# Attention heads of a hybrid diffusion step: values and probabilities turned by VectorE, partial sums folded by accumulating DMAs

**Profiler page.** How to read it: one execution, slowest core, us unless ns; L and a number is a source line. 1 busy time by engine, 2 the same in 40 slices (tenths; PEclk the granted TensorE clock), 3 DMA queues, 4 the chain that set the end, 5 groups by cost and what they waited for, 6 DMA issues and landing times.

```text
span 2594.3 us, 40295 instructions
## 1 busy us (share of the span) xinstructions
PE 2541.8 (98%) x14678; PEld 2488.9 (96%) x14678; DVE 1813.9 (70%) x2843; ACT 952.3 (37%) x1248; POOL 1017.3 (39%) x648
## 2 busy tenths in 40 slices
PE   6999999999999999999999999999999999999997
PEld 3699999999999999999999999999999999999997
DVE  2367777777777777777642389999999999474223
ACT  1233333333333333334322264433333333463223
POOL 0022222211221122222344476666666666573444
PEclk7999999999999999999999999999999999999998
DMA  9885555555655555554344433334443334563332
GB/s 390 324 230 174 191 182 183 181 179 183 202 194 193 171 189 173 194 178 164 132 140 139 142 125 128 129 130 134 133 137 129 129 135 136 170 211 128 124 129 90
DMA packets 129645, 436.10 MB, mean 168 GB/s; under 512 B 16240, under 2 KB 26736, under 8 KB 129536
## 3 DMA queue, kind: packets, MB, share of 16 engines
q1 hardware_dynamic: 114912, 409.23, 46.3%
q0 software_dynamic: 5408, 12.81, 2.0%
q10 hardware_dynamic: 9216, 12.59, 1.5%
HBM read 423.03 MB, written 15.18 MB: 169 GB/s over the span
## 4 chain that ended last, share of the span: by engine, by line
PE 91%; DVE 3%; DMA 3%; ACT 1%; issue 1%; POOL 1%; SPq 0%; ACTq 0%; DVEq 0%; POOLq 0%
PE bank L504 29%; PE bank L506 29%; PE bank L505 29%; DMA map<-in_w_ada_dram 3%; DVE w_lo L400 1%; DVE o_lo L1144 1%; PE bank L614 1%; PE bank L520 1%; PE bank L596 0%; ACT w_hi L732 0%; PE bank L605 0%; POOL o L1517 0%; DVE x L1292 0%; DVE o L1160 0%; PE bank L597 0%
## 5 line engine op out<-in xcount | busy, mean ns | idle before, releaser
L504 PE MATMUL bank<-h_hi,w_hi 128*128 128x384 f32 x3543 | 1194.7, 337 | 2.3 <-DVE h_lo L982 2.3
L506 PE MATMUL bank<-h_hi,w_lo 128*128 128x384 f32 x3543 | 1185.3, 335 | 0.0
L505 PE MATMUL bank<-h_lo,w_hi 128*128 128x384 f32 x3543 | 1184.8, 334 | 0.0
L732 ACT ACTIVATE w_hi<-raw 128x1024 fp32r<-128x1024 f32 x572 | 593.1, 1057 | 786.5 <-PE bank L506 688.7
L400 POOL TENSOR_TENSOR w_lo<-raw,w_hi 128x1024 fp32r<-128x1024 f32 x247 | 602.9, 2458 | 556.8 <-ACT w_hi L732 554.6
L400 DVE TENSOR_TENSOR w_lo<-raw,w_hi 128x1024 fp32r<-128x1024 f32 x325 | 430.3, 1337 | 374.1 <-ACT w_hi L732 358.4
L504 PEld LDWEIGHTS bank<-h_hi,w_hi 128*128 128x128 f32 x3543 | 665.8, 188 | 20.0 <-issue 15.5
L505 PEld LDWEIGHTS bank<-h_lo,w_hi 128*128 128x128 f32 x3543 | 666.0, 188 | 0.7
L506 PEld LDWEIGHTS bank<-h_hi,w_lo 128*128 128x128 f32 x3543 | 665.7, 188 | 0.0
L1368 DVE SCALAR_TENSOR_TENSOR bank<-up,cw,bank 128x399 f32<-128x399 f32 x896 | 487.0, 627 | 0.0
L504 PE MATMUL bank<-o_hi,w_hi 128*128 128x384 f32 x1024 | 344.2, 336 | 6.2 <-DVE o_lo L1144 6.2
(11 more groups left out here) (188 smaller groups left out, 1599.6 us busy)
## 6 DMA issues: line engine op xcount, KB each, us to landing
raw<-in_w_in_even_dram SPq DMA_DIRECT2D x256, 512.0 KB, 4.1
raw<-in_w_in_odd_dram SPq DMA_DIRECT2D x192, 512.0 KB, 3.3
raw<-in_w_ada_dram SPq DMA_DIRECT2D x120, 512.0 KB, 4.2
map<-in_w_ada_dram SPq DMA_DIRECT2D x64, 512.0 KB, 12.8
raw<-in_w_out_even_dram SPq DMA_DIRECT2D x64, 512.0 KB, 3.4
raw<-in_w_out_odd_dram SPq DMA_DIRECT2D x64, 512.0 KB, 3.3
gates<-sg ACTq DMA_DIRECT2D x32, 192.0 KB, 2.3
lg<-gates ACTq DMA_DIRECT2D x32, 192.0 KB, 3.6
```

Of the source, the lines that this page charges most:

```text
L504: pe.matmul(out, w_hi[slot][:, t, :], hi[:, kk, :], start=(kk == 0), stop=False)
L505: pe.matmul(out, w_hi[slot][:, t, :], lo[:, kk, :], start=False, stop=False)
L506: mm = pe.matmul(out, w_lo[slot][:, t, :], hi[:, kk, :], start=False, stop=last)
L732: act.activation(w_hi[mine][:], raw[slot][:], ACT.Copy).then_inc(hi_ready, 1)
```

**Starting point.**

| what | value |
|---|---|
| device time, median of 3 runs | 2597.96 us (2593.33 to 2600.02) |
| the profiled execution | 2596.08 us, its span 2594.3 us |
| busy over the span | TensorE 98%, VectorE 70%, ScalarE 37%, GpSimd 39% |
| busy from 700 to 800 us (heads) | TensorE 100.00, VectorE 74.06, ScalarE 38.89, GpSimd 21.49 us |
| granted TensorE clock, 700 to 800 us | 1.00 of full speed |
| chain that ended last | TensorE 91%, VectorE 3%, DMA 3% |

**Task.**

```python
q, k, v, ga, bg, cg, xin, gb = split(h @ w_in, 8)          # h 384 x 2048, w_in 2048 x 16384
# per head: context queries see context keys; latent queries see latent window + 128 cached keys
p   = softmax(concat([q @ k_win * scale + bias, q @ k_cache * scale]))
o_a = (p_win @ v_win + p_cache @ v_cache) * silu(ga)
o_b = silu(gb) * bg * dwconv3(cg * xin)
out = concat([o_a, o_b]) @ w_out                            # then gate, residual, layernorm
# per layer: shift, scale, gate = split(silu(cond) @ w_ada + b_ada, 3)
```

**Change tried.** The ten transposes of TensorE in a head are gone, with ScalarE's copies after them. VectorE writes `vk` straight from the PSUM bank of the values and `probT` from `prob`, each by 16 transposes of 32-partition blocks (three blocks of 32 x 32 each for the values, seven for the probabilities). On VectorE the attention's scores and maximum now stand ahead of the low halves of strip BG and ahead of the short convolution, and the turning of the folded sums moves from the middle of the softmax to the end of the head. GpSimd's copies and additions for the fold become two DMAs that accumulate within `part`. The stores of new keys and values now also wait for the keys' eviction. `probT` is ordered by query tile first, so the last matmuls read it with a step of three.

The diff, without declarations:

```diff
@@ -577,12 +577,8 @@
                         slab(EVEN, i, k, h_hi, h_lo)
                     strip(CG_)
 
-                evicted(pe, EVEN, i, V_)
                 evicted(pe, EVEN, i, K_)
                 pe.wait_ge(head_done, i + 1)
-                for j in range(3):
-                    ins = pe.transpose(bank[B_V][:, j * P:(j + 1) * P], vT[:, j * P:(j + 1) * P], eye)
-                ins.then_inc(att_T, 1)
                 if first:
                     slab(FIRST, 0, 2 * BG_, h_hi, h_lo, None, SLAB_K // 2, SLAB_K)
                     evicted(pe, FIRST, 0, XIN_)
@@ -598,20 +594,13 @@
                 pe.matmul(bank[B_MISC][:, 0:P], qT[:, 0:TC], kT[:, 0:TC], start=True, stop=True).then_inc(att_S, 1)
                 for k in range(2 * BG_ + first, 2 * BG_ + 3):
                     slab(EVEN, i, k, h_hi, h_lo)
-                pe.wait_ge(p_ready, i + 1)
-                for j in range(3):
-                    for qt in range(2):
-                        n = 2 * j + qt
-                        pe.transpose(bank[B_S0 + n // 4][:, n % 4 * P:(n % 4 + 1) * P],
-                                     prob[:, qt * 3 * P + j * P:qt * 3 * P + (j + 1) * P], eye)
-                pe.transpose(bank[B_S1][:, 2 * P:3 * P], prob[:, 6 * P:7 * P], eye).then_inc(att_PT, 1)
                 slab(EVEN, i, 2 * BG_ + 3, h_hi, h_lo)
 
-                pe.wait_ge(pt_ready, 2 * i + 2)
+                pe.wait_ge(pt_ready, i + 1)
                 pe.wait_ge(vk_ready, i + 1)
                 pe.matmul(bank[B_V][:, 0:TC], vk[:, 0, :], probT[:, 6, :], start=True, stop=True)
                 for j, v in enumerate((vk[:, 1, :], vk[:, 2, :], cv[:])):
-                    mm = pe.matmul(bank[B_V][:, TC:T], v, probT[:, 2 * j:2 * j + 2, :].rearrange("p a b -> p (a b)"),
+                    mm = pe.matmul(bank[B_V][:, TC:T].rearrange("p (a b) -> p a b", a=2), v, probT[:, j:j + 4:3, :],
                                    start=(j == 0), stop=(j == 2))
                 mm.then_inc(att_O, 1)
 
@@ -760,7 +749,6 @@
                     split_high(EVEN, i, 1)
                     split_high(EVEN, i, 2)
                     split_high(EVEN, i, 3)
-                strip_out(V_, vT[:], ACT.Copy)
                 if first:
                     high_half(FIRST, 0, 13)
                 act.wait_ge(kt_free, i + 1)
@@ -774,9 +762,6 @@
                 strip_out(CG_, o[:, ds(i + HEADS, 1), :], ACT.Copy)
                 if first:
                     split_high(FIRST, 0, 7)
-                act.wait_ge(att_T, i + 1)
-                act.wait_ge(kt_free, i + 1)
-                act.activation(vk[:].rearrange("p a b -> p (a b)"), bank[B_V][:, 0:3 * P], ACT.Copy).then_inc(vk_ready, 1)
                 if not first:
                     split_high(EVEN, i, 6)
                     split_high(EVEN, i, 7)
@@ -791,11 +776,6 @@
                     ins = act.activation(p, p, ACT.Copy, scale=stat[:, 3, n:n + 1])
                 ins.then_inc(p_ready, 1)
                 split_high(FIRST if first else EVEN, i, 8)
-                act.wait_ge(att_PT, i + 1)
-                act.activation(probT[:, 0:4, :].rearrange("p a b -> p (a b)"), bank[B_S0][:], ACT.Copy)\
-                   .then_inc(pt_ready, 1)
-                act.activation(probT[:, 4:7, :], bank[B_S1][:, 0:3 * P].rearrange("p (a b) -> p a b", a=3),
-                               ACT.Copy).then_inc(pt_ready, 1)
             even_head(0, True)
             with act.Fori(1, EVEN.bodies) as i:
                 even_head(i, False)
@@ -1063,9 +1043,13 @@
                         for k in {0: (0, 1, 2, 3), 2: (8, 9)}.get(j, ()):
                             low_half(dve, FIRST, 0, k)
                     low_half(dve, FIRST, 0, 12)
+                    turn_values(i, FIRST)
                     low_half(dve, FIRST, 0, 13)
                 else:
-                    for n in range(5):
+                    for n in range(3):
+                        strip_ahead(n)
+                    turn_values(i, EVEN)
+                    for n in range(3, 5):
                         strip_ahead(n)
                     strip_ahead(XIN_)
 
@@ -1077,17 +1061,6 @@
                 ins = dve.tensor_tensor(cx[:, 2 + TC:2 + T], xin[:, TC:T], mix[:, TC:T], ALU.mult)
                 ins.then_inc(bank_free[XIN_ % RING], 1)
                 evicted(dve, EVEN, i, XIN_)
-                strip_ahead(BG_)
-                for tap in range(3):
-                    wt = par_of("short_w")[:, ds(i + tap * KD, 1)]
-                    for a, b, z in ((0, TC, 0), (TC, T, 1)):
-                        src, dst = cx[:, a + z + tap:b + z + tap], mix[:, a:b]
-                        if tap == 0:
-                            ins = dve.tensor_scalar(dst, src, wt, None, ALU.mult)
-                        else:
-                            ins = dve.scalar_tensor_tensor(dst, src, wt, dst, ALU.mult, ALU.add)
-                    step(ins)
-
                 dve.wait_ge(att_S, i + 1)
                 dve.wait_ge(bias_ready, i + 1)
                 for qt, b in ((0, B_S0), (1, B_S1)):
@@ -1099,15 +1072,38 @@
                 dve.tensor_reduce(stat[:, 2, 0:2], prob[:, 0:6 * P].rearrange("p (a b) -> p a b", a=2), AX_X, ALU.max)
                 step(dve.tensor_reduce(stat[:, 2, 2:3], prob[:, 6 * P:7 * P], AX_X, ALU.max))
                 dve.tensor_scalar(stat[:, 0, :], stat[:, 2, :], -1.0, None, ALU.mult).then_inc(max_ready, 1)
+                strip_ahead(BG_)
                 dve.wait_ge(exp_ready, 3 * i + 3)
                 dve.reciprocal(stat[:, 3, :], stat[:, 1, :]).then_inc(recip_ready, 1)
-                if not first:
-                    turn_folded(i)
+                for tap in range(3):
+                    wt = par_of("short_w")[:, ds(i + tap * KD, 1)]
+                    for a, b, z in ((0, TC, 0), (TC, T, 1)):
+                        src, dst = cx[:, a + z + tap:b + z + tap], mix[:, a:b]
+                        if tap == 0:
+                            ins = dve.tensor_scalar(dst, src, wt, None, ALU.mult)
+                        else:
+                            ins = dve.scalar_tensor_tensor(dst, src, wt, dst, ALU.mult, ALU.add)
+                    step(ins)
+                turn_probabilities(i)
                 dve.wait_ge(slab_used, EVEN.used(i, BG_))
                 ins = dve.tensor_tensor(mix, mix, STRIP[BG_ % RING][:, 0:T], ALU.mult)
                 ins.then_inc(bank_free[BG_ % RING], 1)
                 evicted(dve, EVEN, i, BG_)
                 strip_ahead(GB_)
+                if not first:
+                    turn_folded(i)
+
+            def turn_values(i, ph):
+
+                dve.wait_ge(slab_used, ph.used(i, V_))
+                dve.wait_ge(kt_free, i + 1)
+                values = STRIP[V_ % RING][:, 0:T].rearrange("p (a b) -> p a b", b=P)
+                for c in range(0, P, 32):
+                    for t in range(0, P, 32):
+                        ins = dve.transpose(vk[t:t + 32, :, c:c + 32], values[c:c + 32, :, t:t + 32])
+                ins.then_inc(vk_ready, 1)
+                dve.wait_ge(vk_ready, i + 1)
+                dve.sem_inc(bank_free[V_ % RING], 1)
 
             def head_out(i):
 
@@ -1120,9 +1116,18 @@
                 evicted(dve, EVEN, i, GA_)
                 dve.tensor_tensor(head, head, bank[B_V][:, 0:T], ALU.mult).then_inc(head_done, 1)
 
+            def turn_probabilities(i):
+
+                dve.wait_ge(p_ready, i + 1)
+                tiles = prob[:].rearrange("p (n k) -> p n k", k=P)
+                for k in range(0, P, 32):
+                    for q in range(0, P, 32):
+                        ins = dve.transpose(probT[k:k + 32, :, q:q + 32], tiles[q:q + 32, :, k:k + 32])
+                ins.then_inc(pt_ready, 1)
+
             def turn_folded(i):
 
-                dve.wait_ge(part_folded, i)
+                dve.wait_ge(part_folded, 32 * i)
                 dve.transpose(folded[0:32, :], part[0:32].rearrange("p c n -> p (c n)")).then_inc(fold_turned, 1)
                 dve.wait_ge(fold_turned, 2 * i - 1)
                 dve.tensor_reduce(fold_sum[0:32, :], folded[0:32, :].rearrange("p (a b) -> p a b", b=32), AX_X, ALU.add)\
@@ -1452,23 +1457,18 @@
             def fold_partials(i):
 
                 pool.wait_ge(ada_used, EVEN.a(i, PARTS - 1) + 1 + RING)
-                pool.wait_ge(bias_ready, i + 1)
                 pool.sem_inc(fold_go, 1)
-                rows = part[:].rearrange("p c n -> p (c n)")
                 for n, half in enumerate((64, 32)):
-                    done = 3 * (i - 1) + 2 * n
-                    pool.tensor_copy(folded[0:half, :], rows[half:2 * half, :]).then_inc(fold_step, 1)
-                    pool.wait_ge(fold_step, done + 1)
-                    ins = pool.tensor_tensor(rows[0:half, :], rows[0:half, :], folded[0:half, :], ALU.add)
+                    pool.dma_start(part[0:half], part[half:2 * half], accum_op=ALU.add).then_inc(part_folded, 16)
                     if n == 0:
-                        ins.then_inc(fold_step, 1)
```

(13 more changed lines are left out.)

**Estimate beforehand.** The prediction took TensorE to bound the heads, busy throughout at full clock while other engines have slack. From 2598 us it took 17.6 us for transposes and added 2 us, giving 2583 us, range 2576 to 2595 us.

**After the run.** Faster: a run takes 0.53% less time than it did.

The kernel after the change takes 2582.56 us (median of 5 runs, 2579.62 to 2583.71), the kernel before 2593.61 us in the 5 runs it is compared with. The ratio is 0.9947 with a 95% interval of 0.9936 to 0.9957, some 14 us on the 2596.34 us that were the median of 19 further runs of the kernel before; the two medians of five alone lie 11 us apart. The profiled execution took 2579.62 us, its span 2578.1 us.

The account below looks back on a forecast made before the run.

Parts of the forecast that it names:

- The price of a transpose: Attention heads, TensorE: each of ten transposes removed saves 0.11 us, 1.1 us a head, 17.6 us in 16 heads.
- The transposes on VectorE: Heads, VectorE: 2.7 us for values, 4.9 us for probabilities a head, fitting its slack with nearly 4 us left.
- GpSimd's fold: Heads, GpSimd: the fold was off the path and stays off it as DMAs; no time was counted for it.
- The turning of the sums ahead of the projection: After the last head, VectorE: about 3 us of turning ahead of operand splits costs TensorE about 2 us once.

**Why the prediction was right.**

**The main cause.** The kernel is faster because TensorE, the engine that sets the pace of the attention heads, has ten transposes a head less to run. Measured between two executions of the operation that reads a head's last strip (ScalarE's gate), an undisturbed head went from 70.77 to 69.67 us. With ten transposes put back on TensorE, their results unused and all else of the change kept, the head was 70.77 us again and the kernel took 2598.37 us, 1.0009 of the time before, where the change had brought it to 0.9947: a difference of 0.0062, or 16 us.

**The price of a transpose, right.** The prediction took it from the distance of two matmuls around a group of three (0.68 us less two plain steps of 0.17 us) and not from the record of 0.27 us: 0.11 us each, 1.1 us a head, 17.6 us in 16 heads. Each undisturbed head got 1.10 us shorter. By the records the sum would have been 43 us (160 x 0.27 us), three times what came.

**The transposes on VectorE, hidden as forecast, but mis-sized.** The prediction held that VectorE has room for both groups of transposes without making TensorE wait. The estimates were 4.9 us for the 16 pieces of the probabilities and 2.7 us for those of the values; they took 6.65 and 4.67 us. The two sizes (224 and 96 elements a partition, 0.416 and 0.292 us a piece) give 0.97 ns an element and about 0.2 us fixed for each piece, where the two estimates (0.17 and 0.31 us a piece) come to about 0.07 us fixed. So 2.4 us were left ahead of the matmul that reads the probabilities, not nearly 4 us. The first head was on the wrong side, with one wait of 1.3 us. In the others TensorE did not wait for them, since the scores now come first: with VectorE's old order alone put back (low halves and convolution ahead of the scores) the kernel took 2634.46 us, 1.0148 of the time before, with a wait of TensorE for the probabilities in each head. Without that order the change doesn't pay, and the prediction passed over it in half a sentence. The Trainium skill ("VectorE: DVE Perf Modes", section "Rules for kernel authors") sends a 128 x 128 transpose to TensorE where a result in PSUM will do, and to VectorE only one of 32 x 32; by that rule three and seven 128 x 128 tiles would stay on TensorE, with a copy behind them. The measured 0.9947 decides for VectorE here, because it had room and TensorE had none.

**GpSimd's fold, called off the path: this step missed.** The prediction said that GpSimd's copies and additions for the fold cost nothing. With only the fold made by accumulating DMAs in the kernel before, the time was 2593.26 us, 0.9987 (0.9977 to 0.9996). GpSimd's additions held up the two low halves (the subtractions that split a weight slab) which VectorE makes ahead of the softmax (4.30 us for the two in the last head, 2.36 us without the additions), the softmax came late by that, and six heads grew by 3.3 us in all, the first of them by 1.9 us. The term was worth about 3 us and was set at nothing. It hardly showed in the sum, since after the change 2.0 us are lost in the heads in its place, all of them between the first two gates (a wait of 1.3 us for the probabilities, one of 0.8 us for a low half).

**The turning of the sums ahead of the projection, about 2 us, right in size.** The prediction charged 2 us once, because behind the last head VectorE turns the folded sums before it splits the output projection's operands. From the last gate to the end the profiled execution took 2.2 us longer (1380.3 against 1378.1 us), all of it ahead of the projection's first residual addition (63.6 against 61.4 us; 1316.7 us behind it in both). That is one execution of each kernel, where whole runs of one kernel differ by 4 us and more. The picture was too simple: TensorE did wait 2.96 us for the first split, but a later wait for splits of the same operands shrank from 3.16 to 1.67 us, and the granted clock fell behind one of these waits in either kernel. With the last turning moved behind the first splits the time was 2581.43 us (0.9938, 0.992 to 0.9955), not told apart, and most of the loss had only moved, to a wait of 2.72 us for a low half and one of 2.62 us for later splits.

So 2583 us was forecast (the terms 2598 - 17.6 + 2 make 2582.4 us) and 2582.56 us measured; against the noise (the kernel before ran from 2590.84 to 2600.02 us) the closeness of the two is luck. The sum began at 2598 us, the median of three runs, where 19 further ones gave 2596.34 us, and it left out both the 3 us of the fold and the 2.0 us lost in the heads. As a difference, 15 us were forecast and 11 to 14 us came, by the runs of the kernel before that one takes.

**What to carry to other kernels.**

Price an instruction of a pipelined engine by how far it pushes the next one's start, not by its record: that gave 1.1 us a head instead of 2.7 us. Work may be moved to an engine with slack, but look at the deadline of what is moved and not at the busy share: in the heads before the change VectorE was idle over a quarter of the time (busy for 74.06 of 100 us), yet in the wrong order the same work cost 38 us, 1.5%, instead of gaining 14 us. And an engine off the path may still hold up one that is nearly on it, as GpSimd's additions did with VectorE's subtractions (4.30 us for two beside one, 2.36 us without).

**What was not expected of the hardware.**

- A blockwise transpose of VectorE has a fixed part of about 0.2 us, worked out from two sizes: 0.292 us for 96 elements a partition (read from PSUM) and 0.416 us for 224 (read from SBUF). The two differ in their source as well. Two sizes with the same source, SBUF, give nearly the same: records of 0.403 us for 224 elements and 1.23 us for 1024 come to 1.03 ns an element and 0.17 us fixed.
- The clock behind a wait at the projection. This is TensorE's timeline after the change, behind its wait of 2.96 us:

```profile
1203.21 0.34 PE L506 MATMUL bank<-o_hi,w_lo 128*128 128x384 f32 x1
...
1203.92 0.53 PE L506 MATMUL bank<-o_hi,w_lo 128*128 128x384 f32 x1
1204.24 0.53 PE L504 MATMUL bank<-o_hi,w_hi 128*128 128x384 f32 x1
```

Its steps go from 0.17 to 0.32 us and back to 0.17 us at 1207.03 us; the granted clock is 0.50 from 1204 to 1206 us (1.2 GHz) and 1.00 again from 1207 us (2.4 GHz). Some ten matmuls at the lower level cost 1.6 us more. The kernel before did the same behind its wait of 3.16 us (0.63 from 1240 to 1244 us). With the last turning of the sums moved behind the first splits, two waits of 2.72 and 2.62 us had no such stretch behind them. Others that were shorter had one: a wait of 2.51 us in the kernel before with its fold made by DMAs, and, with VectorE's old order put back, four of 1.89 to 2.01 us in the heads, which cost about 1.7 us each besides the wait. The length of the wait alone doesn't tell.

- An accumulating DMA of 256 KB within SBUF took 6.6 us from issue to landing, the one of 128 KB 4.9 us (medians from 700 to 1190 us). GpSimd's own copy and addition had taken 1.74 + 3.24 us for the larger half. The DMA is no faster, but VectorE's pair of low halves beside it took 2.36 us instead of 3.66 to 4.66 us, and issuing it occupied GpSimd for 0.84 us.
